# Splitting 16 meta columns off the wide projections and the attention scores of a two-block kernel

**Trace summary.** One profiled execution on the slowest core, in us unless ns is written; L12 is line 12 of the kernel. 1 busy time (PEld: TensorE's weight loads), 2 busy tenths in 40 slices (PEclk: granted clock), 3 DMA queues, 4 the chain that ended last, 5 costly groups with the idle time before them and its releaser, 6 DMA issues.

```text
span 2223.3 us, 22190 instructions
## 1 busy us (share of the span) xinstructions
PE 1938.7 (87%) x7602; PEld 1232.8 (55%) x7602; DVE 1421.2 (64%) x3218; ACT 547.2 (25%) x1520; POOL 987.5 (44%) x814
## 2 busy tenths in 40 slices
PE   6999999878498999788878868899999999997777
PEld 5677566576375567355657666644457644442222
DVE  1111225443888886568987788898879976655554
ACT  2112034411111111123433237701028701011111
POOL 2000000010244454355764436557768677457775
PEclk9999998788798888897579879999999999999999
DMA  5322244255487677698879778789998899999999
GB/s 169 123 105 103 105 165 143 85 198 191 161 285 264 233 262 280 257 377 324 285 250 340 262 291 262 232 314 396 409 409 308 310 344 409 409 409 409 410 411 362
DMA packets 190625, 614.86 MB, mean 277 GB/s; under 512 B 18097, under 2 KB 18097, under 8 KB 190513
## 3 DMA queue, kind: packets, MB, share of 16 engines
q0 software_dynamic: 111168, 403.64, 49.2%
q1 hardware_dynamic: 76400, 202.92, 24.7%
q10 hardware_dynamic: 2944, 6.89, 0.9%
HBM read 610.22 MB, written 3.15 MB: 276 GB/s over the span
## 4 chain that ended last, share of the span: by engine, by line
PE 60%; POOL 11%; DVE 10%; issue 9%; DMA 5%; ACT 3%; ACTq 0%; SPq 0%; POOLq 0%; DVEq 0%
PE ps L1694 59%; POOL sb_arena L652 9%; DVE sb_arena L1173 4%; POOL sb_wring L652 2%; DMA sb_arena<-in_peer_u,sb_idx 2%; ACT sb_arena L1029 1%; DMA sb_wring<-in_w_out 1%; DMA sb_gains<-in_norm_g 1%; DVE sb_arena L1631 1%; DMA sb_wring<-in_w_in 1%; DVE sb_arena L1306 0%; PE ps L2012 0%; DMA sb_arena<-in_peer_v,sb_idx 0%; DMA sb_wring<-in_peer_u,sb_idx 0%; DVE sb_arena L1637 0%
## 5 line engine op out<-in xcount | busy, mean ns | idle before, releaser
L652 POOL DMA_INDIRECT sb_arena<-in_peer_u,sb_idx x470 | 643.1, 1368 | 1044.0 <-DVE sb_idx L1163 490.6
L1694 PE MATMUL ps<-sb_wring,sb_arena 128*128 128x512 f32 (+2 forms) x1632 | 694.1, 586 | 36.1 <-DMA sb_wring<-in_w_out 14.2
L1173 DVE CUSTOM_DVE_ANT_0 sb_arena<-sb_arena 128x1024 f32<-128x1024 f32 x470 | 558.8, 1222 | 98.9 <-DMA sb_arena<-in_peer_u,sb_idx 96.5
L1694 PE MATMUL ps<-sb_arena,sb_wring 128*128 128x256 f32 (+2 forms) x2688 | 522.0, 357 | 44.6 <-issue 31.3
L1694 PEld LDWEIGHTS ps<-sb_wring,sb_arena 128*128 128x128 f32 x1632 | 310.5, 192 | 409.2 <-issue 365.1
L1694 PEld LDWEIGHTS ps<-sb_arena,sb_wring 128*128 128x128 f32 x2688 | 455.6, 202 | 100.2 <-issue 37.1
L1694 PE MATMUL ps<-sb_arena 128*128 128x64 f32 (+9 forms) x1968 | 348.2, 328 | 53.3 <-ACT sb_arena L1029 13.7
L1694 PEld LDWEIGHTS ps<-sb_arena 128*128 128x128 f32 (+4 forms) x1968 | 277.9, 198 | 118.7 <-issue 78.2
L1694 PE MATMUL ps<-sb_arena,sb_poolw 128*128 128x512 f32 (+1 forms) x424 | 203.2, 604 | 55.9 <-DMA sb_arena<-in_peer_v,sb_idx 36.3
L652 POOL DMA_INDIRECT sb_arena<-in_peer_v,sb_idx x192 | 206.0, 1073 | 101.1 <-issue 40.5
L1202 DVE SCALAR_TENSOR_TENSOR sb_arena<-sb_arena,sb_coef 128x1024 f32<-128x1024 f32 x90 | 115.6, 1284 | 100.1 <-DMA sb_arena<-in_peer_v,sb_idx 99.7
(11 more groups left out here) (236 smaller groups left out, 1382.5 us busy)
## 6 DMA issues: line engine op xcount, KB each, us to landing
sb_wring<-in_peer_v SPq DMA_DIRECT2D x128, 512.0 KB, 6.8
sb_wring<-in_w_in SPq DMA_DIRECT2D x52, 1024.0 KB, 7.5
sb_wring<-in_peer_w_q SPq DMA_DIRECT2D x32, 1024.0 KB, 7.5
sb_wring<-in_w_o SPq DMA_DIRECT2D x16, 1024.0 KB, 7.3
sb_wring<-in_w_out SPq DMA_DIRECT2D x8, 1024.0 KB, 9.5
sb_arena<-in_peer_u,sb_idx POOLq DMA_INDIRECT x470, 7.3
sb_arena<-in_x ACTq DMA_DIRECT2D x8, 512.0 KB, 7.1
sb_wring<-in_w_up_pool SPq DMA_DIRECT2D x4, 1024.0 KB, 7.5
```

The lines of the kernel that those rows point to most:

```text
L652: nc.gpsimd.indirect_dma_start(gathered[buf(n)], None, table, bass.IndirectOffsetOnAxis(ap=idx[:, t, at_:at_ + 1], axis=0))\
L1173: nc.vector.tensor_tensor_reduce(out=gathered[buf(n)], in0=gathered[buf(n)], in1=xn[:, t % TG, :], scale=1.0, scalar=0.0, op0=ALU.mult, op ...
L1694: return nc.tensor.matmul(o, l, r, start=start, stop=stop)
```

**Starting point.**

- median of 3 executions: 2225.13 us
- lowest and highest: 2222.71 and 2240.76 us
- profiled execution, its time: 2225.13 us
- profiled execution, its span: 2223.3 us
- PE busy: 1938.7 us, 87%
- VectorE (DVE) busy: 1421.2 us, 64%
- ScalarE (ACT) busy: 547.2 us, 25%
- GpSimd (POOL) busy: 987.5 us, 44%
- mean granted TensorE clock: 0.92

**Reference program.**

```python
proj = jnp.einsum('bld,dn->bln', h, w_in)
u_pool, z_pool, q, k, v, z_attn, f_logit, g_pool, g_attn = jnp.split(proj, _split_points(), axis=-1)
y_pool = causal_multiscale_pool(u_pool, pool_w, pool_scale) * jax.nn.silu(z_pool)
log_f = jax.nn.log_sigmoid((f_logit + b_forget).astype(jnp.float32))
y_attn = forgetting_attention(q, k, v, log_f).reshape(B, L, ATTN_WIDTH) * jax.nn.silu(z_attn)
merged = (jax.nn.sigmoid(g_pool) * jnp.einsum('blc,cd->bld', y_pool, w_up_pool)
          + jax.nn.sigmoid(g_attn) * jnp.einsum('blc,cd->bld', y_attn, w_up_attn))
return x + jnp.einsum('bld,de->ble', merged, w_out)
```

**Modification.** In group 0, u and k are computed by `feature_major` as in group 1, two feature blocks of 256 columns per bank. The 16 meta columns of all four feature blocks are then computed into one more bank (`um`, `km`), with the same weights again. f is split likewise (`f0`, `fm`). ScalarE evacuates u and k in two copies each; VectorE evacuates `um`, `km` and `fm`. Group 0 uses eight banks of the ring for these where it used nine. In `scores1`, every query block now forms the scores of the 256 or fewer non-meta keys first, with decay and mask, then those of the 16 meta keys; for i = 0 to 2 they lie behind the others in the same bank, for i = 3 in the next bank. `transposes1` reads the meta weights at the end.

```diff
@@ -304,12 +304,17 @@
-
-            for c in range(2 if g else CH):
+            for c in range(2):
                 ring(f"u{g}{c}", "A")
-            for c in range(2 if g else CH):
+            if g == 0:
+                ring("um", "V")
+            for c in range(2):
                 ring(f"k{g}{c}", "A")
+            if g == 0:
+                ring("km", "V")
             ring(f"f{g}", "V")
+            if g == 0:
+                ring("fm", "V")
@@ -385,8 +390,8 @@
-            for name, c0, tag in (("zp", Z, f"zp{g}1"), ("u", U, f"u{g}1" if g else "u03"),
-                                  ("k", K, f"k{g}1" if g else "k03"), ("q", Q, f"q{g}1"),
+            for name, c0, tag in (("zp", Z, f"zp{g}1"), ("u", U, "um" if g == 0 else f"u{g}1"),
+                                  ("k", K, "km" if g == 0 else f"k{g}1"), ("q", Q, f"q{g}1"),
@@ -721,16 +726,13 @@
-                if g == 0:
-                    for name, dst in (("u", uT), ("k", kT)):
-                        for c in range(CH):
-                            wait_group(act, f"{name}0{c}")
-                            freed(nc.scalar.copy(dst[:, c, 0:LG], bank(f"{name}0{c}")[:, 0:LG]), f"{name}0{c}")
...
+                for c in range(2):
+                    wait_group(act, f"u{g}{c}")
+                    freed(nc.scalar.copy(uT[:, 2 * c:2 * c + 2, META:LG], halves(f"u{g}{c}")), f"u{g}{c}")
+                for c in range(2):
+                    wait_group(act, f"k{g}{c}")
+                    freed(nc.scalar.copy(kT[:, 2 * c:2 * c + 2, META + W * g:META + W * g + W], halves(f"k{g}{c}")),
+                          f"k{g}{c}")
@@ -1349,17 +1351,28 @@
-                if g:
+                if g == 0:
+                    wait_group(dve, "um")
+                    freed(nc.vector.tensor_copy(uT[:, :, 0:META], bank("um")[:, 0:CH * META]
+                                                .rearrange("p (c m) -> p c m", c=CH)), "um")
+                    wait_group(dve, "km")
+                    freed(nc.vector.tensor_copy(kT[:, :, 0:META], bank("km")[:, 0:CH * META]
+                                                .rearrange("p (c m) -> p c m", c=CH)), "km")
+                else:
                     nc.vector.tensor_copy(uT[:, :, 0:META], utail[:]).then_inc(pooled, 1)
...
+                if g == 0:
+                    wait_group(dve, "fm")
+                    freed(nc.vector.tensor_scalar(lf[0:H, 0, 0:META], bank("fm")[0:H, 0:META], gains[0:H, 40:41],
+                                                  None, ALU.add), "fm")
@@ -1749,19 +1751,27 @@
+                    if meta and g == 0:
+                        wait_bank(pe, meta)
+                        for c in range(CH):
+                            for k in range(KC):
+                                last = mm(bank(meta)[:, c * META:(c + 1) * META], wk(w, k)[:, c * P:(c + 1) * P],
+                                          hT[:, k, 0:META], k == 0, k == KC - 1)
+                        finished(last)
...
+                feature_major("u", "um")
+                feature_major("k", "km")
...
+                if g == 0:
+                    wait_bank(pe, "fm")
+                    for k in range(KC):
+                        last = mm(bank("fm")[0:H, 0:META], f_w[:, k, :], hT[:, k, 0:META], k == 0, k == KC - 1)
+                    finished(last)
@@ -1801,17 +1811,12 @@
-                    if i < NT - 1:
-                        parts = [(psum[:, b, 0:META + w], 0, META + w)]
-                    else:
-                        parts = [(psum[:, b + 1, 0:META], 0, META), (psum[:, b, 0:w], META, META + w)]
-                    for o, k0, k1 in parts:
+                    mb, mc = (b, w) if i < NT - 1 else (b + 1, 0)
+                    for o, k0, k1 in ((psum[:, b, 0:w], META, META + w), (psum[:, mb, mc:mc + META], 0, META)):
                         mm(o, q, kT[lo:lo + HD, h // 2, k0:k1], True, False)
-                        last = mm(o, eye8[:, h:h + 1].to_broadcast([H, P]), negc[:, k0:k1], False, k1 == META)
-                        if k1 > META:
-                            last = mm(o[:, k1 - k0 - P:k1 - k0], identb[:], masks[:, 0, :], False, True)
+                        last = mm(o, eye8[:, h:h + 1].to_broadcast([H, P]), negc[:, k0:k1], False, k0 == 0)
+                        if k0:
+                            last = mm(o[:, i * P:w], identb[:], masks[:, 0, :], False, True)
@@ -1819,11 +1824,10 @@
-                    first_, meta_ = (META, 0) if i < NT - 1 else (0, NT * P)
                     for j in range(i + 1):
...
+                    nc.tensor.transpose(meta_ps(n, i), Pb[:, n % 2, (i + 1) * P:(i + 1) * P + META], ident[:])\
                         .then_inc(pT_done, 1)
```

**Forecast.** TensorE (PE) was taken to bound the kernel, nearly without a gap through group 0's dense stage and first attention. 13.4 + 7 + 11.7 + 2 = +34 us on the profiled execution gave 2259 us, range 2245 to 2275.

**Outcome.** Change in run time: +1.6%.

The changed kernel is slower: 2269.65 us, median of four timed runs (2248.38 to 2274.22), beside 2229.97 for the kernel before on the same chip. The ratio, which goes by the means of the four timed runs of each, is 1.0155, 95% interval 1.0119 to 1.0193, so about +35 us; the medians are 39.7 us apart. All 37 executions of the changed kernel on record have a median of 2265.6 us. The forecast was 2259 us and +34 us. The profiled execution has a span of 2259.0 us, against 2223.3 before, +35.7 us.

A forecast was written before the change was run, and what follows sets the result against it.

The forecast's parts named there:

- The signs that were named: Trace: narrow runs near 0.112 us a half, clock under 1.00 from 55 to 90 us, attention at 145, later stages +32 to 34.
- Dense work, +13.4: Group 0 dense stage: narrow u and k halves add 14.3 us, narrow f 1.0, saved columns take off 1.9.
- 64-column form: Nearest trace row for narrow u and k matmuls: 128x128 weights, 0.112 us a half, set by the weight load.
- The clock in it, +7: Group 0 dense stage: clock falls inside both small runs, u and k, 3.5 us each; bounds 0 and 12.
- the fall halfway, priced at 4.9: Clock falling midway through a small run: 3.2 us on its halves plus 1.7 on dense matmuls behind.
- Rival B: Clock holds through the small runs of the dense stage: +27 us, 2252 us; chance 0.26.
- clock rule of the Trainium skill: Activity releases the throttle, idleness restores it; PE not idling in the dense stage, the 7 us clock loss would be 0.
- Attention, group 0, +11.7: First attention: 0.73 us a head from two 16-column pairs (+0.64), mask boundary (+0.09), gate load (+0.05), fewer columns (-0.05).
- rival E: Clock also falls in group 0's attention, 1.7 us a fall: 2273 us for eight heads, 2286 for sixteen; chance 0.13.
- Group 1, +2: First attention of group 1: +2 us of a possible 7, since VectorE sets much of the pace; bounds 0 and 8.
- Rival C: Narrow dense matmul hides its weight load and costs about its columns: 2239 us, not slower than 1%; chance 0.07.
- rival D: Columns 0 to 16 in front leave accesses off round boundaries; aligned forms run better: some 2195 us; chance 0.02.

The follow-up runs named there:

- interleaved kernel: Changed kernel with each narrow matmul of um and km issued right behind the wide one using the same weights; 2248.25 us, ratio 1.011 against the kernel before.
- second trace of the kernel before: The kernel before, unchanged, run again for another trace; 2234.43 us in a single execution.
- dense-only kernel: Changed kernel with `scores1` and `transposes1` as in the kernel before, so only u, k and f are split; 2251.57 us, ratio 1.011 against the kernel before.

**Why the prediction was right, and where it was not.**

The direction, the place and the mechanism of the large terms were right, and 2269.65 us lies inside 2245 to 2275. That the sum came so near, +34 us forecast against +35.7 in the profiled execution, is partly luck. The two clock effects were priced about 7 us too low, 4.4 in the dense stage and 2.9 in the attention. Against that stand 0.9 us less of dense work, 2 of group 1 that were not found, 1.5 because this execution's low stretch at the start was shorter than in the kernel before, and 1.7 less between 257 us and the end, where traces differ by more than that. The signs that were named came, but the attention began at 148 us, not 145, and later stages stood 36 to 38 us later, not 32 to 34.

- **Dense work, +13.4.** Measured +12.5 with the clock equal. The 64-column form was the right row: 0.106 to 0.112 us for 128x128 weights with 16 columns as with 64. The bound of 0.19 was far off. The narrow part of f cost less than its 0.06 a half: f takes 3.94 us in the interleaved kernel, 3.46 of it wide at 0.216, so 0.03 each, 0.5 instead of 1.0 us.
- **The clock in it, +7.** Right in kind, too small. The two low stretches lasted 10.1 us (57.1 to 67.2) and 13.4, and lost about half of that, some 5 and 6.7, where 3.5 each was taken. The clock fell after 35 and 24 of 64 halves and stayed down through the rest of the run and into the wide matmuls behind it. The interleaved kernel gives the same figure, about 11.4 us with the start counted equal. The step that missed is the choice of 3.5 us between 1.7 and 4.9: the fall halfway, priced at 4.9, is what came in u, and k's low stretch lasted longer behind its run than the 3.3 us of the earlier trace rows. Rival B, the steady clock, is out. The clock rule of the Trainium skill ("TensorE: Matmul & The Clock Gate", Part 1) as the prediction quotes it, that idleness brings the throttle back, does not account for these falls: PE is busy in all of the time before those at 57 and 81 us.
- **Attention, group 0, +11.7.** The 0.73 us a head is exact (6.24 to 6.97 in block 1), each part of it as priced: pairs of 0.32, 0.10 at the boundary, 0.05 in the gate. The stage took 14.6 us more. The other 2.9 are in the low stretch at 149 us, which is rival E in a small form: one fall, not eight. It is not the change's alone. The second trace of the kernel before has a low stretch there too, and so has the dense-only kernel at 146.6 us, both of 3.2 us. But every trace with the split scores has more of it, 6 to 10 us in this stage; the stage took 107.3 to 111.1 us in these seven and 94.5 to 96.2 in the three with the old scores. So the split also brings more low clock here, and the prediction's sum had nothing for it. One count in the prediction is off: between mask and gate the active rows change three times (128 to 64, to 8, to 128), where it says two more changes of mode. The sum goes by the rows, so it does not feel this. The low stretch in the second trace of the kernel before:

```profile
126.40:129.60 3.20, 3.20 (x9) 2.58 (x9) 0.67 (x3) 0.47 (x2) 0.00 (x0) 0.50 1.05 399
```

- **Group 1, +2.** Nothing was found, but 2 us could not have been seen. From the first to the last mask of its first attention it took 145.4, 142.7 and 142.7 us in the three traces with the old scores, and 141.4 to 145.1 in the five with the changed kernel's. That VectorE's pace covered the extra work fits the 397 us above; it is not shown by itself. (The wide scores there have 384 and 512 keys, the `0:w` of the diff; "256 or fewer" in the description of the change holds for group 0.)
- **Rival C** (load hidden) and **rival D** (an aligned form runs better) are out: 0.106 us for 16 columns, and nothing else got faster.

Executions of one kernel differ by more than 20 us in these runs, 2214.65 to 2238.5 for the kernel before on one chip. Part of it is the clock: the fastest of those had a mean granted clock of 0.926, the slowest 0.919. What decides that from one execution to the next is open.

**What to carry to other kernels.**

Splitting 16 columns off an fp32 matmul with 128x128 weights costs a whole weight load, here 0.11 us for what had cost 0.013 as part of the wide one: keep a small remainder in the wide matmul if the bank has room, even at one bank per feature block. If narrow matmuls must be, set each beside a wide one; here a run of them cost the clock, and the wide matmuls behind it paid too. And put the matmul that can hide the next load last: in the order of pairs and mask, 0.14 us a head depended on it.

**What had not been expected.**

The prediction did not have this, though the expectation of its run did. Adding useless columns to a load-bound matmul made the dense stage faster: 64 columns instead of 16 cost nothing (0.107 us against 0.106) and kept the granted clock at 1.00 through a run in which it otherwise fell to 0.50, for 8.9 us. And 16-column matmuls whose weights are only 8 columns wide took about 0.03 us each, a quarter of those with 128.
